# Four reorderings in a one-layer decoder kernel: a first weight split in halves, a unit cut around the transposes, two copies swapped, and an output that is turned to token rows and stored in four pieces

## The chip, the cores and the metric

The kernel runs on one core of a Trainium2 chip. The metric is the device time in microseconds (us) of one execution. The engines are named as in the profile: PE is TensorE's matrix multiplies, PEld its weight loads, DVE VectorE, ACT ScalarE, POOL GpSimd, SP SyncE, which only starts transfers here. A `q` behind an engine's name marks its transfer queue.

## The reference

One decoder layer over 256 tokens of width 1024, all in float32: a hybrid mixer (a gated linear recurrence on 512 channels beside attention with 8 heads on the other 512), cross-attention with 4 heads into 256 memory tokens, and PEER, a mixer that picks for every token 128 of 16,384 single-neuron experts. A final RMSNorm follows.

```python
x = x + mixed @ w_out
x = x + memory_cross_attention(rmsnorm(x, ln_cross_g), rmsnorm(mem, ln_mem_g), w_cq, w_ck, w_cv, w_co)
x = x + peer_ffn(rmsnorm(x, ln_ffn_g), peer_wq, peer_subkeys, peer_u, peer_v)
...
def rmsnorm(x, g):
    xf = x.astype(jnp.float32)
    y = xf * lax.rsqrt(jnp.mean(xf * xf, axis=-1, keepdims=True) + EPS)
    return (y * g.astype(jnp.float32)).astype(x.dtype)
```

## The kernel before

The program for each engine is written out by hand, and the engines meet only through semaphores: each engine runs its list in order, and a wait holds up all that stands behind it on that engine.

**Split products.** Every float32 product is made of three faster ones: a tile is split into a high part (a rounding copy, on ScalarE) and a low part (the original minus the high part, on VectorE), and TensorE adds high x high, high x low and low x high.

**Units.** The dense projections are cut into 38 units of 256 weight columns. For unit `u`, SP loads 1 MB of weights into one of four buffers `wraw`; `w_high(u)` (L495) splits off the high part into one of two buffers `wsp[:, u % 2]`; `w_low(u)` (L856) makes the low part (for two units GpSimd does, L449); TensorE's `unit(u)` (L1349) then runs 48 multiplies over eight chunks of 128 inputs; `take_out(u)` (L508) or a residual addition empties the sums. `w_high(u)` may not overwrite its buffer before unit `u - 2` is done (`s_wmm`), and the multiplies of `u` may not start before `w_low(u)` is done (`s_wl`).

**Norms.** Before the cross-attention (norm 2) and before PEER (norm 3) the rows are scaled token by token into `xs` (L875 on VectorE or L675 on ScalarE), TensorE turns the 16 blocks of 128 x 128 (`transposes`, L1319), `t_high` (L532) copies eight chunks out with the gain as their scale, and `t_low` (L880) makes their low parts, of which the first unit behind the norm needs the first to begin. In `after_norm`, ScalarE makes one half of the weight split for the unit after next (L682) ahead of `t_high` and the other half (L684) behind it. Unit `U_CV3`, the last of the memory values, needs nothing of the norm; it stands ahead of norm 2's transposes.

**Cross-attention.** For each head, TensorE makes the scores (L1445), VectorE takes the maximum and ScalarE the exponentials (`cross_exp`, L615), VectorE divides (L959), TensorE turns the probabilities (L1455), ScalarE copies them out (`probs_t`, L625), TensorE multiplies by the values (`cross_pv`, L1467) into one bank, and ScalarE (`cross_out`, L697) and VectorE (`cross_low`, L1070) take high and low parts out of that bank. `cross_pv(h)` waits until `cross_low(h - 1)` has read the bank.

**PEER.** TensorE goes over all 128 x 128 experts: 128 steps with the rows of `u`, then 128 steps with the rows of `v` (L1603, L1604), both split on the way by ScalarE and VectorE. In the meantime VectorE picks each token's experts, and GpSimd adds the gates into a map in memory by 192 indirect transfers (L462), which the second half reads back (`wblk`) before its first step. 48 tokens go another way, by gathered rows (`acc_s`).

**The end.** The result lies turned: eight chunks `fin[:, c]` of 128 channels by 256 tokens. For the last two of the 128 steps TensorE goes chunk by chunk (`v_chunk`, L1614, six multiplies a chunk). ScalarE had copied the sparse part (L831), VectorE had added the residual (L1298); now VectorE adds the finished sums of each chunk (L1302), ScalarE squares it (L834) and multiplies it by the final gain (L835), and TensorE adds up the squares over the channels by products with a column of ones (`square_sum`, L1620), interleaved with the chunks. After the last: square root (L837, `fin_dev`), reciprocal (L1304, `fin_rec`), a product on TensorE that spreads the reciprocals over all partitions (L1660), eight multiplies on VectorE (L1308), and as each is done a store of 128 KB, by turns on SP's and ScalarE's queue (L405, L840). The host turns the array.

## Time and profile before

| | |
|---|---|
| median of 3 runs | 980.06 us (979.57 to 982.13) |
| profiled execution | 980.02 us, of which the span (first to last event) is 978.2 us |
| busy: PE / DVE / ACT / POOL | 965.0 / 789.3 / 549.8 / 487.7 us |
| mean granted clock of TensorE | 0.997 of full speed |
| moved by transfers | 235.12 MB, mean 240 GB/s |

All times in the rows are from the start of the span. A row of a timeline gives start, length, engine, line, operation, output and input, the count of instructions drawn together, and in brackets how long the engine had stood idle before and what ended that. The ends of multiplies are modelled by the profiler; the starts of weight loads are the firmer mark. The 1.82 us between span and execution time lie outside of what the profile shows.

### The profile page before, as it was taken

The numbers are of one execution on the slowest core, as the hardware profiler recorded it, in microseconds if no ns is written. First come the engines' busy times: TensorE is split into PE (matmuls) and PEld (weight loads), VectorE is DVE, ScalarE is ACT, GpSimd is POOL, SyncE is SP. The second block draws the span as 40 slices with busy tenths as digits, with TensorE's granted clock in tenths as the row PEclk, the third lists the DMA queues.
The fourth block names the chain that finished last, engine by engine and source line by source line (L and its number), as shares of the span: only waits on it lengthen the run. The fifth ranks groups of instructions, "written<-read, shape, count | busy, mean of one in ns | idle before, by whom it ended". The sixth has DMA issues, their size and how long they took to land.

```text
span 978.2 us, 18476 instructions
## 1 busy us (share of the span) xinstructions
PE 965.0 (99%) x7043; PEld 933.4 (95%) x7043; DVE 789.3 (81%) x1543; ACT 549.8 (56%) x979; POOL 487.7 (50%) x315
## 2 busy tenths in 40 slices
PE   8999999999999999999999999999999999999997
PEld 8999899999999999999998888889999999999997
DVE  5758666455999999999988787777899998989894
ACT  6776555545555646455464565546555555555554
POOL 1000001001388888888788888827388863323200
PEclk9999999999999999999999999999999999999998
DMA  9689764524637687878878877869999999999981
GB/s 319 211 295 339 246 228 152 204 87 133 212 55 206 169 212 181 212 171 202 204 197 203 192 174 195 201 195 317 324 356 354 358 361 365 344 353 365 392 287 44
DMA packets 134683, 235.12 MB, mean 240 GB/s; under 512 B 38656, under 2 KB 88576, under 8 KB 134240
## 3 DMA queue, kind: packets, MB, share of 16 engines
q1 hardware_dynamic: 97680, 208.14, 63.1%
q0 software_dynamic: 36224, 25.70, 14.1%
q8 instruction: 29, 0.48, 0.2%
q10 hardware_dynamic: 720, 0.57, 0.2%
q14 instruction: 30, 0.25, 0.1%
HBM read 216.38 MB, written 17.97 MB: 240 GB/s over the span
## 4 chain that ended last, share of the span: by engine, by line
PE 54%; POOL 32%; issue 7%; DVE 3%; DMA 2%; ACT 2%; DVEq 0%; POOLq 0%; ACTq 0%
POOL wmap L462 32%; PE acc L1349 18%; PE acc L1603 11%; PE bank L1603 10%; PE bank L1604 5%; PE acc L1604 5%; DMA wmap<-gate,widx 1%; DVE wsp L856 1%; PE bank L1467 1%; PE bank L1445 1%; PE bank L1378 0%; DMA wblk<-wmap 0%; ACT xt L532 0%; DMA xr<-x 0%; ACT wsp L495 0%
## 5 line engine op out<-in xcount | busy, mean ns | idle before, releaser
L462 POOL DMA_INDIRECT wmap<-gate,widx x192 | 322.3, 1679 | 90.9 <-issue 59.7
L738 ACT ACTIVATE hl<-raw 128x1024 fp32r<-128x1024 f32 x192 | 202.7, 1058 | 82.5 <-PE bank L1569 41.6
L1092 DVE TENSOR_TENSOR hl<-raw,hl 128x1024 fp32r<-128x1024 f32 x99 | 121.0, 1223 | 26.2 <-ACT hl L738 25.9
L1536 PE MATMUL bank<-xt,hl 128*128 128x256 f32 x480 | 135.9, 283 | 0.0
L1537 PE MATMUL bank<-xt,hl 128*128 128x256 f32 x480 | 135.8, 283 | 0.0
L1538 PE MATMUL bank<-xt,hl 128*128 128x256 f32 x480 | 135.7, 283 | 0.0
L485 POOL DMA_INDIRECT vg<-v,idx_v x48 | 74.1, 1544 | 118.8 <-DVE acc_s L1233 98.8
L1099 DVE TENSOR_TENSOR hl<-raw,hl 128x512 fp32r<-128x512 f32 x186 | 119.5, 688 | 17.0 <-ACT hl L738 15.7
L1603 PE MATMUL bank<-whl,hl 128*128 128x416 f32 x380 | 121.0, 368 | 0.7 <-DVE acc L1241 0.7
L1603 PE MATMUL acc<-whl,hl 128*128 128x416 f32 x380 | 121.5, 370 | 0.0
L1349 PE MATMUL acc<-xt,wsp 128*128 128x256 f32 x960 | 119.6, 285 | 1.6 <-DVE xt L880 0.9
L1349 PEld LDWEIGHTS acc<-xt,wsp 128*128 128x128 f32 x960 | 116.6, 191 | 2.7 <-issue 1.5
L856 DVE TENSOR_TENSOR wsp<-wraw,wsp 128x2048 fp32r<-128x2048 f32 x35 | 80.2, 2291 | 47.6 <-ACT wsp L495 47.2
L1568 PE MATMUL bank<-xt,hl 128*128 128x512 f32 x288 | 102.4, 399 | 0.0
L1604 PE MATMUL bank<-whl,hl 128*128 128x208 f32 x380 | 98.0, 258 | 0.0
L1604 PE MATMUL acc<-whl,hl 128*128 128x208 f32 x380 | 97.9, 258 | 0.0
L495 ACT ACTIVATE wsp<-wraw 128x2048 fp32r<-128x2048 f32 x35 | 66.9, 1913 | 53.7 <-PE acc L1349 53.7
L1537 PEld LDWEIGHTS bank<-xt,hl 128*128 128x128 f32 x480 | 92.0, 192 | 0.0
L1538 PEld LDWEIGHTS bank<-xt,hl 128*128 128x128 f32 x480 | 92.0, 192 | 0.0
L1536 PEld LDWEIGHTS bank<-xt,hl 128*128 128x128 f32 x480 | 91.9, 191 | 0.0
L476 POOL DMA_INDIRECT aw_s<-adump,idx_a x48 | 72.3, 1507 | 26.4 <-issue 14.3
L748 ACT ACTIVATE act_w<-bank 128x208 f32<-128x208 f32 x80 | 27.6, 345 | 97.1 <-PE bank L1538 96.7
(284 smaller groups left out, 2253.4 us busy)
## 6 DMA issues: line engine op xcount, KB each, us to landing
raw<-u_t SPq DMA_DIRECT2D x128, 512.0 KB, 4.5
raw<-v SPq DMA_DIRECT2D x128, 512.0 KB, 5.8
wmap<-zeros SPq DMA_DIRECT2D x6, 2048.0 KB, 11.7
wblk<-wmap SPq DMA_DIRECT2D x62, 192.0 KB, 6.0
wraw<-w_in SPq DMA_DIRECT2D x9, 1024.0 KB, 9.3
wraw<-w_pq SPq DMA_DIRECT2D x8, 1024.0 KB, 5.2
wraw<-w_ck SPq DMA_DIRECT2D x4, 1024.0 KB, 8.0
wraw<-w_cv SPq DMA_DIRECT2D x4, 1024.0 KB, 7.7
```

The source lines that it names most:

```text
L462: nc.gpsimd.indirect_dma_start(out=wmap, out_offset=bass.IndirectOffsetOnAxis(ap=set_ranks(widx, k)[:, h, r:r + 1], axis=0), in_=set_ranks ...
L738: nc.scalar.activation(eslot(k, 0, second), raw[:, k // 2, k % 2], ACT.Copy).then_inc(ready, 1)
L856: V.tensor_tensor(wsp[:, u % 2, 1], wraw[:, u % WRAW], wsp[:, u % 2, 0].bitcast(F32), ALU.subtract).then_inc(s_wl, 1)
L1092: V.tensor_tensor(eslot(k, 1, second), raw[:, k // 2, k % 2], eslot(k, 0, second).bitcast(F32), ALU.subtract).then_inc(ready, 1)
L1099: last = V.tensor_tensor(eslot(k, 1, False)[:, q], raw[:, k // 2, k % 2, q], eslot(k, 0, False)[:, q].bitcast(F32), ALU.subtract)
L1349: last = pe.matmul(dst, a, b, start=(c == c0 and n == 0), stop=(c == c1 - 1 and n == 2))
L1536: pe.matmul(dst, uh[:, c], xt[:, c, 0], start=(c == 0), stop=False)
L1537: pe.matmul(dst, uh[:, c], xt[:, c, 1], start=False, stop=False)
L1538: last = pe.matmul(dst, ul[:, c], xt[:, c, 0], start=False, stop=(c == DC - 1))
L1568: pe.matmul(dst, uh[:, c], flat(xt[:, c]), start=(c == 0), stop=False, skip_group_check=True)
L1603: pe.matmul(both, vh[:, q], whole, start=first, stop=False, skip_group_check=True)
L1604: last = pe.matmul(both[:, 0], vl[:, q], whole[:, 0], start=False, stop=False, skip_group_check=True)
```

## The change

1. The weight split of unit 1 is made in two halves on ScalarE and VectorE, each with a semaphore of its own for the first (`s_wh1`, `s_wl1`), and TensorE runs unit 1 in two parts of four chunks each.
2. Unit `U_CV3` is cut: six of its chunks stay ahead of norm 2's transposes, two go behind. In `after_norm` for that unit, `t_high` now comes first and the weight split for the unit after next follows it whole.
3. In the cross-attention, `probs_t` of head 2 and `cross_exp` of head 3 change places on ScalarE.
4. At the end, TensorE no longer sums the squares chunk by chunk: VectorE adds the squares of chunks 0 to 6 into one chunk between its other additions, and TensorE makes two sums (chunk 0, which holds those seven, and chunk 7). ScalarE weights chunks 0 to 5 by the gain, VectorE chunks 6 and 7. TensorE turns the weighted chunks to token rows (`out_rows`: 16 transposes, the first eight as soon as four chunks are weighted). Each token then lies on a partition, so the reciprocal is a scale per partition: ScalarE scales the first 128 tokens, VectorE the second 128, each in two pieces of 128 x 512, and each piece is one store of 256 KB. The spreading product, the eight multiplies and the eight stores of 128 KB go. The output is (256, 1024) rather than (1024, 256); what the host did to turn it goes too.

```diff
--- before.py
+++ after.py
@@ -81,6 +81,8 @@
 HALVES = 0
 WEAVE = 92
 WIDE0 = 80
+RUN = 7
+GAINS = 6
 ROUTE0 = 95
 
 
@@ -103,6 +105,7 @@
         acc_s = at("acc_s", 12 * K, [2, D])
         fin = at("fin", 24 * K, [DC, T])
         ysq = at("ysq", 32 * K, [DC, T])
+        orow = at("orow", 40 * K, [TT, D])
         xr = at("xr", 128 * K, [TT, D])
         xt = at("xt", 136 * K, [DC, 2, T], F32R)
         raw = at("raw", 152 * K, [2, 2, D])
@@ -220,7 +223,9 @@
         s_raw = [sem(f"s_raw{i}") for i in range(4)]
         s_uh, s_ul, s_um, s_ua = (sem(n) for n in ("s_u_high", "s_u_low", "s_u_mm", "s_u_gelu"))
         s_ad, s_ws, s_fma, s_al = (sem(n) for n in ("s_act_dumped", "s_sparse_weights", "s_sparse_fma", "s_al_sums"))
+        s_wh1, s_wl1 = sem("s_w1_first_high"), sem("s_w1_first_low")
         s_rtr, s_xe, s_xa = sem("s_residual_transposed"), sem("s_residual_taken"), sem("s_residual_added")
+        s_run, s_ft, s_fina, s_fgd = sem("s_squares_run"), sem("s_fin_turned"), sem("s_fin_act"), sem("s_fin_gain_dve")
         s_us = sem("s_u_halves_added")
         s_stg, s_sst, s_sbk, s_ix = (sem(n) for n in (
             "s_sparse_staged", "s_sparse_stored", "s_sparse_back", "s_sparse_index"))
@@ -400,11 +405,12 @@
                     sp.dma_start(flat(xr2[:]), xres).then_inc(s_xr2, 16)
                 if j % 2 and (j + 3) // 2 < NWB:
                     weights((j + 3) // 2)
-            for c in range(0, DC, 2):
-                sp.wait_ge(s_fin, c + 1)
-                sp.dma_start(out[P * c:P * c + P, :], fin[:, c]).then_inc(s_out, 16)
-            sp.wait_ge(s_out, 16 * DC // 2)
-            sp.wait_ge(s_outa, 16 * DC // 2)
+            for k in range(2):
+                sp.wait_ge(s_fin, k + 1)
+                q = slice(512 * k, 512 * k + 512)
+                sp.dma_start(out[P:2 * P, q], orow[:, 1, q]).then_inc(s_out, 16)
+            sp.wait_ge(s_out, 16 * 2)
+            sp.wait_ge(s_outa, 16 * 2)
 
 
         @block.gpsimd
@@ -562,7 +568,9 @@
             act.wait_ge(s_wr[0], 16)
             split0(4, 8).then_inc(s_wh, 1)
             t_high(0, "ln_mix", xt, 4, DC)
-            w_high(1)
+            act.wait_ge(s_wr[1], 16)
+            for c0 in range(0, DC, 4):
+                nc.scalar.activation(wsp[:, 1, 0, c0:c0 + 4], wraw[:, 1, c0:c0 + 4], ACT.Copy).then_inc(s_wh1 if c0 == 0 else s_wh, 1)
             act.wait_ge(s_mem, 16)
             for t in range(TT):
                 squares(1, t, mr, kct[:].rearrange("p (t c) n -> p t (c n)", t=TT))
@@ -677,6 +685,10 @@
 
             def after_norm(u, k, gain):
 
+                if u == U_CV3:
+                    t_high(k, gain, xt)
+                    w_high(u + 2)
+                    return
                 act.wait_ge(s_wr[(u + 2) % WRAW], 16 * ((u + 2) // WRAW + 1))
                 act.wait_ge(s_wmm, u + 1)
                 nc.scalar.activation(wsp[:, u % 2, 0, 0:4], wraw[:, (u + 2) % WRAW, 0:4], ACT.Copy)
@@ -709,8 +721,8 @@
             w_high(U_CO + 1)
             cross_exp(2)
             cross_out(1)
+            probs_t(HEADS + 2, 2 * T)
             cross_exp(3)
-            probs_t(HEADS + 2, 2 * T)
             cross_out(2)
             probs_t(HEADS + 3, 2 * T)
             cross_out(3)
@@ -829,15 +841,28 @@
             for c in range(DC):
                 act.wait_ge(s_al, c + 1)
                 nc.scalar.activation(fin[:, c], vbank(c)[:, DT:T + DT], ACT.Copy).then_inc(s_ysp, 1)
-            for c in range(DC):
+            def fin_square(c):
                 act.wait_ge(s_ya, c + 1)
                 nc.scalar.activation(ysq[:, c], fin[:, c], ACT.Square).then_inc(s_fs, 1)
+
+            def fin_gain(c):
                 nc.scalar.activation(fin[:, c], fin[:, c], ACT.Copy, scale=pcol("ln_final", c)).then_inc(s_fg, 1)
+
+            for c in range(DC):
+                fin_square(c)
+                if c in (0, 1, 3, 5):
+                    fin_gain((c + 1) // 2)
+            for c in range(4, GAINS):
+                fin_gain(c)
             act.wait_ge(s_ss, 1)
             nc.scalar.activation(fin_dev, acc[:, 0, 0:TT], ACT.Sqrt, bias=tcol[:, 3:4], scale=1.0 / D).then_inc(s_fd, 1)
-            for c in range(1, DC, 2):
-                act.wait_ge(s_fin, c + 1)
-                act.dma_start(out[P * c:P * c + P, :], fin[:, c]).then_inc(s_outa, 16)
+            act.wait_ge(s_frc, 1)
+            for k in range(2):
+                act.wait_ge(s_ft, 2 * k + 1)
+                q = slice(512 * k, 512 * k + 512)
+                nc.scalar.activation(orow[:, 0, q], acc[:, 2 + k], ACT.Copy, scale=fin_rec[:, 0:1]).then_inc(s_fina, 1)
+                act.wait_ge(s_fina, k + 1)
+                act.dma_start(out[0:P, q], orow[:, 0, q]).then_inc(s_outa, 16)
 
 
         @block.vector
@@ -899,7 +924,10 @@
             dve.wait_ge(s_wh, 1)
             split0(4, 8).then_inc(s_wl, 1)
             t_low(0, "ln_mix", xt, 4, DC)
-            w_low(1)
+            for c0 in range(0, DC, 4):
+                dve.wait_ge(s_wh1 if c0 == 0 else s_wh, 1 if c0 == 0 else 2)
+                V.tensor_tensor(wsp[:, 1, 1, c0:c0 + 4], wraw[:, 1, c0:c0 + 4], wsp[:, 1, 0, c0:c0 + 4].bitcast(F32),
+                                ALU.subtract).then_inc(s_wl1 if c0 == 0 else s_wl, 1)
             for t in range(TT):
                 tile_norm(1, t, mr, mr)
             unit(0)
@@ -1293,19 +1321,36 @@
                     sparse_fma(c)
                     c += 1
             dve.wait_ge(s_xr2, 16)
-            for c in range(DC):
+            def residual_add(c):
                 dve.wait_ge(s_ysp, c + 1)
                 V.tensor_tensor(fin[:, c], fin[:, c], xr2[:, c], ALU.add).then_inc(s_xa, 1)
+
+            for c in range(DC - 1):
+                residual_add(c)
             for c in range(DC):
+                if c == 1:
+                    residual_add(DC - 1)
                 dve.wait_ge(s_xa, c + 1)
                 dve.wait_ge(s_yc, c + 1)
                 V.tensor_tensor(fin[:, c, NS:T], vbank(c)[:, 0:DT], fin[:, c, NS:T], ALU.add).then_inc(s_ya, 1)
+                if 2 <= c < RUN:
+                    dve.wait_ge(s_fs, c)
+                    if c > 2:
+                        dve.wait_ge(s_run, c - 2)
+                    V.tensor_tensor(ysq[:, 0], ysq[:, 0], ysq[:, c - 1], ALU.add).then_inc(s_run, 1)
+            dve.wait_ge(s_fs, RUN)
+            dve.wait_ge(s_run, RUN - 2)
+            V.tensor_tensor(ysq[:, 0], ysq[:, 0], ysq[:, RUN - 1], ALU.add).then_inc(s_run, 1)
+            for c in range(GAINS, DC):
+                dve.wait_ge(s_fs, c + 1)
+                V.tensor_scalar(fin[:, c], fin[:, c], pcol("ln_final", c), None, ALU.mult).then_inc(s_fgd, 1)
             dve.wait_ge(s_fd, 1)
             V.reciprocal(fin_rec, fin_dev).then_inc(s_frc, 1)
-            dve.wait_ge(s_fb, 1)
-            dve.wait_ge(s_fg, DC)
-            for c in range(DC):
-                V.tensor_tensor(fin[:, c], fin[:, c], acc[:, 1, 0:T], ALU.mult).then_inc(s_fin, 1)
+            dve.wait_ge(s_frc, 1)
+            for k in range(2):
+                dve.wait_ge(s_ft, 2 * k + 2)
+                q = slice(512 * k, 512 * k + 512)
+                V.tensor_scalar(orow[:, 1, q], bank[k][:], fin_rec[:, 1:2], None, ALU.mult).then_inc(s_fin, 1)
 
 
         @block.tensor
@@ -1325,6 +1370,11 @@
 
                 if u == 0:
                     pe.wait_ge(s_w0l, 1)
+                elif u == 1:
+                    if part[0] == 0:
+                        pe.wait_ge(s_wl1, 1)
+                    else:
+                        wsplit(pe, u)
                 elif part[0] == 0:
                     wsplit(pe, u)
                     if u >= 2:
@@ -1389,7 +1439,8 @@
             keep_busy(4, acc[:, 3], ident[:])
             unit(0, xt, (s_tl, 0), part=(0, 4))
             unit(0, xt, (s_tl, 0), part=(4, DC))
-            unit(1, xt)
+            unit(1, xt, part=(0, 4))
+            unit(1, xt, part=(4, DC))
             transposes(1, mr)
             unit(2, xt)
             unit(3, xt)
@@ -1433,8 +1484,9 @@
             last.then_inc(s_gmm, 1)
             for u in range(U_OUT + 1, U_CV3):
                 unit(u, mixt)
-            unit(U_CV3, memt)
+            unit(U_CV3, memt, part=(0, 6))
             transposes(2, xs)
+            unit(U_CV3, memt, part=(6, DC))
 
             def cross_scores(h):
                 n = HEADS + h
@@ -1651,15 +1703,22 @@
                 pe.wait_ge(s_ysp, c + 1)
                 v_chunk(KEYS - 2, c)
                 v_chunk(KEYS - 1, c).then_inc(s_yc, 1)
-                if c >= 2:
-                    square_sum(c - 2)
-            square_sum(DC - 2)
+            def out_rows(c0, c1):
+                for t in range(TT):
+                    for c in range(c0, c1):
+                        o = P * (c % 4)
+                        last = pe.transpose(vbank(2 + 2 * t + c // 4)[:, o:o + P], fin[:, c, P * t:P * t + P], ident[:])
+                    last.then_inc(s_ft, 1)
+
+            pe.wait_ge(s_ya, 6)
+            pe.wait_ge(s_fg, 4)
+            out_rows(0, 4)
+            pe.wait_ge(s_run, RUN - 1)
+            square_sum(0)
             square_sum(DC - 1).then_inc(s_ss, 1)
-            pe.wait_ge(s_frc, 1)
-            for t in range(TT):
-                last = pe.matmul(acc[:, 1, P * t:P * t + P], fin_rec[:, t:t + 1].broadcast_to([P, P]), ident[:],
-                                 start=True, stop=True, skip_group_check=True)
-            last.then_inc(s_fb, 1)
+            pe.wait_ge(s_fg, GAINS)
+            pe.wait_ge(s_fgd, DC - GAINS)
+            out_rows(4, DC)
 
 
 def kernel(**inputs):
@@ -1692,8 +1751,8 @@
     sgate = nc.dram_tensor("sgate", (P * NSD, 1), F32, kind="Internal").ap()
     sidx = nc.dram_tensor("sidx", (P * NSD, 1), U32, kind="Internal").ap()
     xres = nc.dram_tensor("xres", (P, DC * T), F32, kind="Internal").ap()
-    out = nc.dram_tensor("out", (D, T), F32, kind="ExternalOutput").ap()
+    out = nc.dram_tensor("out", (T, D), F32, kind="ExternalOutput").ap()
     w = {k: ap[k] for k in ("w_in", "w_ck", "w_cv", "w_out", "w_cq", "w_co", "w_pq")}
     build(nc, ap["x"], ap["mem"], ap["par"], ap["wa"], ap["wx"], w, ap["keys_t"], ap["u_t"], ap["v"], wmap, adump, sgate, sidx, xres, out)
     r = run(nc, [arrays], core_ids=[0])
-    return np.roll(r.results[0]["out"].reshape(D, T), -NS, axis=1).T.reshape(1, T, D)
+    return np.roll(r.results[0]["out"].reshape(T, D), -NS, axis=0).reshape(1, T, D)
```

## Rows read from the trace of the kernel before

**Rows 1.** Waits of TensorE, 260 to 979 us: total, times, longest us
```profile
PE bank L1603 <- DVE acc L1241: 0.7, 1, 0.7
```

**Rows 2.** Timeline of the first two units, ScalarE, VectorE, TensorE's loads
```profile
10.57 5.85 PEld L1349 LDWEIGHTS acc<-xt,wsp 128*128 128x128 f32 x48 [0.22 <-issue]
...
12.92 1.96 ACT L495 ACTIVATE wsp<-wraw 128x2048 fp32r<-128x2048 f32 x1
...
14.91 2.29 DVE L856 TENSOR_TENSOR wsp<-wraw,wsp 128x2048 fp32r<-128x2048 f32 x1 [0.47 <-ACT wsp L495]
...
17.26 5.80 PEld L1349 LDWEIGHTS acc<-xt,wsp 128*128 128x128 f32 x48 [0.84 <-DVE wsp L856]
```

**Rows 3.** Timeline around norm 2: unit U_CV3, transposes, first unit behind
```profile
155.48 5.83 PEld L1349 LDWEIGHTS acc<-wsp,memt 128*128 128x128 f32 x48
...
159.70 1.15 ACT L675 ACTIVATE xs<-xr,stat 128x1024 f32<-128x1024 f32 x1 [0.23 <-DVE stat L872]
161.25 1.77 PEld L1319 LDWEIGHTS bank<-ident,xs 128*128 128x128 f32 x16
...
164.12 11.74 PEld L1349 LDWEIGHTS acc<-xt,wsp 128*128 128x128 f32 x96 [1.09 <-issue]
```

**Rows 4.** Timeline of norm 3, the second eight transposes and what follows
```profile
229.96 0.86 PEld L1319 LDWEIGHTS bank<-ident,xs 128*128 128x128 f32 x8 [1.15 <-DVE xs L875]
...
230.44 3.03 ACT L532 ACTIVATE xt<-bank,pars 128x256 fp32r<-128x256 f32 x8 [0.57 <-PE bank L1319]
...
231.91 8.86 PEld L1349 LDWEIGHTS acc<-xt,wsp 128*128 128x128 f32 x72 [0.22 <-issue]
```

**Rows 5.** Timeline of the cross-attention, heads 2 and 3
```profile
198.64 0.60 PE L1455 MATMUL bank<-ident,pbuf 128*128 128x128 f32 x4
...
199.77 0.47 ACT L615 ACTIVATE pbuf<-bank,stat 128x256 f32<-128x256 f32 x1 [1.94 <-DVE stat L1065]
...
200.69 0.59 ACT L625 ACTIVATE ptr<-bank 128x512 f32<-128x512 f32 x1
...
201.56 2.29 DVE L856 TENSOR_TENSOR wsp<-wraw,wsp 128x2048 fp32r<-128x2048 f32 x1
...
204.00 0.69 DVE L1070 TENSOR_TENSOR oct<-bank,oct 128x512 fp32r<-128x512 f32 x1 [0.15 <-ACT oct L697]
...
204.91 1.61 PEld L1467 LDWEIGHTS bank<-ptr,vc 128*128 128x128 f32 x8
```

**Rows 6.** Waits of GpSimd, 0 to 262 us
```profile
POOL wmap L462 <- DVE widx L1157: 30.8, 1, 30.8
```

**Rows 7.** The chain of work that ended last: start us, us, what
```profile
961.79 2.01 PE acc L1614 x18
```

**Rows 8.** Timeline of the end, from the sixth chunk's addition to the stores
```profile
967.50 0.38 DVE L1302 TENSOR_TENSOR fin<-bank,fin 128x208 f32<-128x208 f32 x1 [0.74 <-PE bank L1614]
...
967.91 0.42 ACT L834 ACTIVATE ysq<-fin 128x256 f32<-128x256 f32 x1 [0.30 <-DVE fin L1302]
...
968.24 0.49 ACT L835 ACTIVATE fin<-fin,pars 128x256 f32<-128x256 f32 x1
...
969.47 0.96 PE L1620 MATMUL acc<-ones,ysq 128*128 128x1 f32 x8
...
971.26 0.26 ACT L837 ACTIVATE stat<-acc,tcol 128x2 f32<-128x2 f32 x1 [0.30 <-PE acc L1620]
...
972.90 2.74 DVE L1308 TENSOR_TENSOR fin<-fin,acc 128x256 f32<-128x256 f32 x8 [1.18 <-PE acc L1660]
973.35 2.32 SPq L405 DMA_DIRECT2D out<-fin  x4
973.68 2.33 ACTq L840 DMA_DIRECT2D out<-fin  x4
```

**Rows 9.** Busy time by stretch: each engine's, then PEclk, transfer share, GB/s
```profile
971.50:972.00 0.50, 0.23 (x1) 0.23 (x2) 0.17 (x1) 0.02 (x1) 0.00 (x0) 0.95 0.00 0
974.50:977.00 2.50, 0.00 (x0) 0.00 (x0) 1.14 (x4) 0.00 (x0) 0.00 (x0) 0.50 1.04 339
```

## The prediction, on record before the change was run

> **What bounds the kernel now.** I read the page first: TensorE is busy almost throughout, so an edit elsewhere counts only where TensorE waits or where the span ends after TensorE's work. Then the waits of TensorE, to find those places; then the timeline at each place the change touches; last the stretches of the end.
>
> The reader should see how few the waits are. Behind the first units, TensorE stands before unit 1's weights (0.84 us by its loads) [rows 2], before the first unit behind norm 2 [rows 3], for a short time in the cross-attention and behind norm 3, and then not until the handover to the second half of PEER, 0.7 us [rows 1]. In all the rest it runs at its own pace, so what is saved early arrives late, unless something with its own clock stands at that handover. There is one candidate, GpSimd's 192 additions into the map, which must be done before the second half begins. But GpSimd's first addition stood waiting for VectorE's routing [rows 6], which follows TensorE's key scores: it starts earlier by what TensorE saves, and then runs at its own pace as before. So both sides of the handover move together.
>
> The end is another matter. From 961.79 us the order is a chain across three engines, and the last 4.85 us, from the first store's issue at 973.35 to the span's end at 978.2, are transfer [rows 8].
>
> **The change, part by part.**
>
> *Unit 1 in halves.* TensorE's loads of unit 0 end at 10.57 + 5.85 = 16.42; unit 1 starts at 17.26, when the 2.29 us subtraction is done. VectorE was free at 14.91 - 0.47 = 14.44 and waited for ScalarE's copy, which began at 12.92 and takes 1.96 [rows 2]. Half of it is done by about 13.9, so the first half of the subtraction (an estimate of 1.2 us) runs from 14.44 to 15.65, before TensorE is free. The second half is done by about 16.9; TensorE needs it only after half of unit 1 (2.9 us). Gain: at most 0.84; a multiply that follows without a pause starts about 0.1 behind its load, so I take 0.75, with 0.6 and 0.84 as ends.
>
> *Unit `U_CV3` cut around the transposes.* Its 48 loads take 161.25 - 155.48 = 5.77, so six chunks (36) take 4.33 and end at 159.81. The first eight of sixteen transposes (1.77 in all) end at 160.70; the others need ScalarE's scaled rows, done at 159.70 + 1.15 = 160.85 [rows 3]. They run from 160.91 to 161.80, the two chunks left (1.44) to 163.24. Is the first operand of the next unit there by then? At norm 3, where ScalarE is also free, the first unit starts 1.95 after the second eight transposes [rows 4]: 162.86. So the unit starts at 163.24, not 164.12: 0.88 earlier; I take 0.85.
>
> What is queued behind: the weight split of the unit after next now waits for `U_CV3` to end (163.3) and for all of `t_high`. `t_high` starts 0.48 behind the transposes and takes 3.03 [rows 4], so to 164.4; the copy (1.96) ends at 166.4, the subtraction (2.29) [rows 2] at 168.7. TensorE wants it at 163.24 + 5.77 = 169.0. It fits by 0.3, and if it doesn't, that much comes off. Ends: 0.6 and 0.9.
>
> *The two copies swapped.* `probs_t` of head 2 could run once TensorE's transposes end at 198.64 + 0.60 = 199.24, but stood behind head 3's exponentials and ended at 201.28. In front of them it ends at about 199.95, and `cross_pv(2)` starts some 0.8 earlier. That isn't kept: `cross_pv(3)` needs `cross_low(2)`, which on VectorE stands behind a weight subtraction of 2.29, and that stands behind head 3's division, which comes 0.1 later because the exponentials start at about 199.9 instead of 199.77. `cross_low(2)` started at 204.00, of which 0.15 was a wait for ScalarE that goes; it then ends near 204.60 instead of 204.69, and `cross_pv(3)`, which TensorE itself delayed to 204.91, starts near 204.66 [rows 5]. Gain 0.25 of the 0.8; the wait moves from head 2 to head 3. Ends: 0 and 0.4.
>
> Front together: 0.75 + 0.85 + 0.25 = 1.85 us.
>
> *The end, up to the first store.* Three chunks of `v_chunk` take 2.01 and end at 963.80 [rows 7], so 0.67 each, without the sums between them: chunk c ends at 962.46 + 0.67c, the last at 967.15, and TensorE is past its loads at 966.9. VectorE now has two things per chunk, the addition (0.38) and the running addition of squares (128 x 256, as L1308, 0.34 each in a row of eight) [rows 8]: 0.72 against TensorE's 0.67, so VectorE sets the pace. Its addition of chunk 2 starts 0.1 behind that chunk, at 963.9; five pairs (chunks 2 to 6) lead to 967.4, chunk 7's addition to 967.75, the last running addition to 968.15. If nothing overlaps from one instruction to the next, 0.42 + 0.38 a pair, it is 968.7. ScalarE is not in the way: up to its last square it has seven squares and four gains, 7 x 0.42 + 4 x 0.49 = 4.9 in full lengths but 4.5 with the overlap shown between L834 and L835 (0.33 from start to start) [rows 8], and its first starts at 962.9. TensorE turns the first four chunks between 967.2 and 968.1, under cover of VectorE's work; without that cover it would cost 0.9.
>
> Then two sums instead of one: two took 0.96, and the root started 0.65 after the last sum's start when that had nothing to wait for; so the root is at 968.2 + 0.48 + 0.65, about 969.3. The reciprocal was ready 0.46 behind the root's start (972.90 - 1.18 = 971.72 against 971.26) [rows 8]: 969.76. The other eight transposes run at the same time (0.9, to 970.1). Gains of chunks 4 to 7 on ScalarE and VectorE are done by 969.1, hidden behind the sums.
>
> What goes: from the reciprocal at 971.72 to the first store's issue at 973.35, the spreading product and the first multiply, 1.63. What comes: one scaled copy of 128 x 512 out of the sum banks, nearest rows 0.59 on ScalarE and 0.69 on VectorE [rows 5]. First issues at 970.40 (ScalarE) and 970.50 (SP); then a second piece on each, issued at about 971.1 (SP) and 971.45 (ScalarE, whose issue of 0.34 stands between its two copies). So the first store starts 2.92 earlier. Ends: 2.2 (968.7 for VectorE and waits of 0.2) and 3.1.
>
> *The stores.* They are not set by the last issue. In 974.50 to 977.00 the transfer engines are full (share 1.04) at 339 GB/s [rows 9], and the 1.05 MB of output takes 3.1 us at that rate, which with the delays at both ends makes the 4.85. The bytes are the same. The first pair (0.52 MB, 1.55 us) is still moving when the second is issued, so there is no gap: first issue to end stays 4.85. The end: 970.43 + 4.85 = 975.28, a gain of 2.92.
>
> **The sum.** The profiled execution, 980.02 us with 1.82 around its span, is 0.04 below the median of the runs. 980.02 - 1.85 - 2.92 = 975.25; I say **975.3 us**.
>
> **A rule of the Trainium skill that speaks against it.** TensorE's granted clock was full until 971.98 (the mean of 0.95 in 971.50 to 972.00) [rows 9], after sums of one column and a wait, and 0.50 thereafter: 1.2 instead of 2.4 GHz. The Trainium skill, TensorE: Matmul & The Clock Gate, Part 4 (PE-mode transpose), says that transposes do not count as busy for the clock the way products do. By that rule the new end, in which the last full products stop at 966.9 and only transposes and thin sums follow, would lose the clock earlier than by the row; its time is the third rival below, 976.2 against 975.3.
>
> **The rivals.**
>
> 1. *The forecast*, 975.3; with its own ends 974.4 to 976.2. Chance 0.52.
> 2. *The last issue decides, not the rate.* Pieces of 2 KB per partition, not 1 KB, might move faster than 339 GB/s. Then the end lies as far behind the last issue as before: 978.2 - (976.01 - 0.34) = 2.53, with 128 KB more (0.39) 2.92, on 971.45: 974.4, so 0.9 earlier: 974.4 us. For it: nothing in the rows but the size; against it the full share. Chance 0.12.
> 3. *The clock falls before the sums.* Sums of 0.96 at half speed cost about 0.9 more, while the transposes behind them still end ahead of VectorE's second piece: 976.2. For it: it did fall behind just such work; against it: in the old end it took until 971.98, 2 us behind the last addition. Chance 0.12.
> 4. *The front gains stop at the handover*, because GpSimd's chain does not move: 1.85 lost, 977.1. For it: TensorE did wait there [rows 1]; against it: what GpSimd's start waited for [rows 6]. Chance 0.12, a quarter of it beyond the bound of 0.3%.
> 5. *VectorE's running addition costs a full round trip each*, 0.25 more on six: 976.8. Chance 0.05.
> 6. *The other side: the stores fall to a slow rate.* Each piece writes half of every 4 KB row of the output, where the old stores wrote one whole block. If 1.05 MB took 3.1 + 4.77 = 7.9 us or more, a rate below 133 GB/s, the whole gain would be gone; below 97 GB/s the kernel would be slower by 0.3% (983.0). Nothing in the rows shows stores of this form; 339 GB/s is the nearest. Chance 0.05.
>
> About 0.02 is left for what I don't see, at no change.
>
> **How the numbers follow.** A measurement of this kernel can tell about 0.3%, 2.94 us: faster is below 977.1, slower above 983.0. Faster: 0.52 + 0.12 + 0.12 + 0.03 + 0.04 = 0.83. Within: 0.09 + 0.01 + 0.01 + 0.02 = 0.13. Slower: 0.04. The range reaches from just below rival 2 to just above rival 4, with some room for the spread of the runs (979.57 to 982.13): 973.9 to 977.3.
>
> **What would show it.** Right: unit 1's loads start near 16.4; the first unit behind norm 2 about 1.6 earlier than before, with no wait of its successor; TensorE's wait in the cross-attention before `cross_pv(3)`; GpSimd's first addition and the handover both about 1.85 earlier; the root near 967.5, the first store near 968.6, the span's end near 973.4. Wrong: a wait of VectorE before the running additions, PEclk of 0.5 before the root, a new wait of TensorE at the handover, or stores that take much more or less than 4.85 us from first issue to end.

## The result, and the profile after

| | before | after |
|---|---|---|
| median | 979.57 us (978.93 to 982.13, 6 runs) | 974.42 us (973.53 to 975.87, 6 runs) |
| profiled execution | 980.02 us, span 978.2 | 973.53 us, span 971.6 |

The ratio is 0.994, with an interval of 0.9927 to 0.9953 (the two medians stand as 0.9947 to 1): faster by more than the 0.3% that can be told. Taken on 979.57 the ratio gives 973.7 us, just below the low end of the predicted range (973.9); 975.3 was 0.9 above the measured median.

**Where the 6.6 us between the two spans came from.** I cut both traces at four marks: unit 0's first weight load, the first load of PEER's first half, the first load of the chunks at the end, the first store's issue. Before them, the rows of before that are not shown above (timelines; the second is VectorE's, the others TensorE's):

```profile
284.64 0.19 PEld L1536 LDWEIGHTS bank<-xt,hl 128*128 128x128 f32 x1
...
650.37 1.03 DVE L1221 TENSOR_TENSOR act_w<-act_w,wblk 128x384 f32<-128x384 f32 x2 [2.17 <-DMA wblk<-wmap]
...
656.70 0.19 PEld L1603 LDWEIGHTS bank<-whl,hl 128*128 128x128 f32 x1 [0.98 <-DVE acc L1241]
...
657.24 0.19 PEld L1603 LDWEIGHTS acc<-whl,hl 128*128 128x128 f32 x1 [0.24 <-ACT act_s L753]
...
961.53 0.41 PEld L1614 LDWEIGHTS acc<-whl,hl 128*128 128x128 f32 x3
...
971.77 1.09 PE L1660 MATMUL acc<-ident,stat 128*128 128x128 f32 x4 [0.55 <-DVE stat L1304]
```

| stretch | before | after | saved |
|---|---|---|---|
| unit 0's first load to PEER's first load | 284.64 - 10.57 = 274.07 | 282.31 - 10.63 = 271.68 | 2.39 |
| on to the first load of the chunks | 961.53 - 284.64 = 676.89 | 957.97 - 282.31 = 675.66 | 1.23 |
| on to the first store's issue | 973.35 - 961.53 = 11.82 | 967.05 - 957.97 = 9.08 | 2.74 |
| on to the span's end | 978.2 - 973.35 = 4.85 | 971.6 - 967.05 = 4.55 | 0.30 |

The start (10.57 against 10.63) takes 0.06 back: 6.60 together. The second line is the surprise: the change touches nothing there. It arose at the handover: TensorE's first load of the second half comes 653.91 - 284.64 = 369.27 behind PEER's first load in before and 651.57 - 282.31 = 369.26 after, and the two waits of before in the rows above, 0.98 and 0.24, are 1.22.

The timeline of the first units after, answering [rows 2]:

```profile
10.63 11.60 PEld L1399 LDWEIGHTS acc<-xt,wsp 128*128 128x128 f32 x96 [0.22 <-issue]
...
12.97 2.06 ACT L573 ACTIVATE wsp<-wraw 128x1024 fp32r<-128x1024 f32 x2
...
14.42 2.35 DVE L929 TENSOR_TENSOR wsp<-wraw,wsp 128x1024 fp32r<-128x1024 f32 x2
```

Both units' 96 loads are now one row without a pause: 11.60, where before they took 17.26 + 5.80 - 10.57 = 12.49. Saved: 0.89.

The timeline around norm 2, answering [rows 3], TensorE's loads, then ScalarE and VectorE:

```profile
160.05 0.86 PEld L1364 LDWEIGHTS bank<-ident,xs 128*128 128x128 f32 x8 [0.19 <-ACT xs L683]
160.87 1.50 PEld L1399 LDWEIGHTS acc<-wsp,memt 128*128 128x128 f32 x12
162.29 11.59 PEld L1399 LDWEIGHTS acc<-xt,wsp 128*128 128x128 f32 x96
...
160.52 3.03 ACT L538 ACTIVATE xt<-bank,pars 128x256 fp32r<-128x256 f32 x8 [0.53 <-PE bank L1364]
163.39 1.96 ACT L501 ACTIVATE wsp<-wraw 128x2048 fp32r<-128x2048 f32 x1
...
165.39 2.29 DVE L881 TENSOR_TENSOR wsp<-wraw,wsp 128x2048 fp32r<-128x2048 f32 x1 [0.76 <-ACT wsp L501]
```

The last twelve loads of `U_CV3` cover norm 2, and the next unit follows without a wait at 162.29, which is 151.66 behind unit 0's first load, where it was 153.55: 1.89, so 1.00 more than unit 1 gave. The weight split ends at 165.39 + 2.29 = 167.68 and its unit starts near 168.1: no wait there. The 96 loads take 11.59 for 11.74, another 0.15.

The timeline of the cross-attention, answering [rows 5]:

```profile
197.31 0.60 ACT L633 ACTIVATE ptr<-bank 128x512 f32<-128x512 f32 x1 [1.45 <-PE bank L1507]
...
199.59 2.28 DVE L881 TENSOR_TENSOR wsp<-wraw,wsp 128x2048 fp32r<-128x2048 f32 x1
201.79 0.69 DVE L1098 TENSOR_TENSOR oct<-bank,oct 128x512 fp32r<-128x512 f32 x1
...
202.59 1.59 PEld L1519 LDWEIGHTS bank<-ptr,vc 128*128 128x128 f32 x8 [0.51 <-issue]
```

`cross_pv(3)` now waits 0.51 for `cross_low(2)`, which stands right behind a weight subtraction of 2.28. (The row names no releaser; the experiment with `cross_low` ahead shows it.) Its start is 191.96 behind unit 0's first load, before 194.34: 2.38, of which 0.34 arose here.

Where the handover had a wait of 0.7 [rows 1], the waits of TensorE from 260 us on show only one, at the end. The timeline of VectorE shows why the handover is clean:

```profile
PE acc L1710 <- ACT fin L849: 0.4, 1, 0.4
```

```profile
646.83 0.56 DVE L1249 TENSOR_TENSOR act_w<-act_w,wblk 128x384 f32<-128x384 f32 x1 [0.50 <-DMA wblk<-wmap]
```

VectorE waited 0.50 for `wblk`, the first blocks of the map, in before 2.17; in before its list was late by that at the last sums (L1241), which must be read from the bank before TensorE's second half may use it, and TensorE stood from 655.72 to 656.70.

The timeline of the end, answering [rows 8], and the stretches, answering [rows 9]:

```profile
960.92 0.42 DVE L1340 TENSOR_TENSOR ysq<-ysq 128x256 f32<-128x256 f32 x1 [0.20 <-ACT ysq L846]
...
964.14 0.43 DVE L1343 TENSOR_TENSOR ysq<-ysq 128x256 f32<-128x256 f32 x1
...
964.85 0.95 PE L1672 MATMUL acc<-ones,ysq 128*128 128x1 f32 x8
...
965.84 0.26 ACT L858 ACTIVATE stat<-acc,tcol 128x2 f32<-128x2 f32 x1 [0.40 <-PE acc L1672]
...
966.13 0.60 PE L1710 MATMUL bank<-ident,fin 128*128 128x128 f32 x4
966.13 0.17 DVE L1348 RECIPROCAL stat<-stat 128x2 f32<-128x2 f32 x1 [1.03 <-ACT stat L858]
966.33 0.69 ACT L863 ACTIVATE orow<-acc,stat 128x512 f32<-128x512 f32 x1 [0.23 <-PE acc L1710]
966.33 1.41 DVE L1353 TENSOR_SCALAR orow<-bank,stat 128x512 f32<-128x512 f32 x2
967.05 0.37 ACTq L865 DMA_DIRECT2D out<-orow  x1
967.11 1.00 SPq L411 DMA_DIRECT2D out<-orow  x2
...
968.18 0.34 ACTq L865 DMA_DIRECT2D out<-orow  x1
```

```profile
967.00:967.50 0.50, 0.00 (x0) 0.00 (x0) 0.50 (x2) 0.05 (x2) 0.00 (x0) 1.00 0.00 0
...
968.50:970.50 2.00, 0.00 (x0) 0.00 (x0) 0.00 (x0) 0.00 (x0) 0.00 (x0) 0.50 1.03 380
```

TensorE's last transposes end at 966.73 and its granted clock is still full at 967.50. The stores move at 380 GB/s, where 339 was shown before.

### The profile page after: what moved, and what is told of

Its sections match the earlier page's. It is cut to its first block, busy times and chain, and to the rows that moved or that the text cites. A ratio compares the mean times of both kernels' runs of the same rounds, so it can differ in the third digit from the quotient of the medians.

```text
span 971.6 us, 18460 instructions
## 1 busy us (share of the span) xinstructions
PE 961.6 (99%) x7031; PEld 931.1 (96%) x7031; DVE 790.6 (81%) x1546; ACT 550.5 (57%) x979; POOL 486.8 (50%) x315
## 4 chain that ended last, share of the span: by engine, by line
PE 97%; ACT 1%; DVE 1%; DMA 0%; issue 0%; ACTq 0%; DVEq 0%
PE acc L1399 23%; PE acc L1655 11%; PE bank L1655 11%; PE bank L1620 9%; PE bank L1589 8%; PE bank L1588 8%; PE bank L1590 8%; PE bank L1656 5%; PE acc L1656 5%; PE bank L1621 5%; PE bank L1573 1%; PE bank L1497 1%; PE bank L1364 1%; PE bank L1519 1%; PE bank L1428 0%; DMA xr<-x 0%
## 5 line engine op out<-in xcount | busy, mean ns | idle before, releaser
L468 POOL DMA_INDIRECT wmap<-gate,widx x192 | 319.1, 1662 | 90.3 <-issue 59.2
L491 POOL DMA_INDIRECT vg<-v,idx_v x48 | 76.9, 1602 | 118.1 <-DVE acc_s L1261 97.8
L881 DVE TENSOR_TENSOR wsp<-wraw,wsp 128x2048 fp32r<-128x2048 f32 x34 | 77.9, 2291 | 46.8 <-ACT wsp L501 46.4
```

The lines of the kernel that those rows point to most:

```text
L468: nc.gpsimd.indirect_dma_start(out=wmap, out_offset=bass.IndirectOffsetOnAxis(ap=set_ranks(widx, k)[:, h, r:r + 1], axis=0), in_=set_ranks ...
L881: V.tensor_tensor(wsp[:, u % 2, 1], wraw[:, u % WRAW], wsp[:, u % 2, 0].bitcast(F32), ALU.subtract).then_inc(s_wl, 1)
```

## The experiments

**Each half of the change alone.** One kernel holds parts 1 to 3 and the old end, the other the new end and the old front.

```diff
 # the front alone, against the changed kernel
-            for k in range(2):
-                act.wait_ge(s_ft, 2 * k + 1)
...
+            for c in range(1, DC, 2):
+                act.wait_ge(s_fin, c + 1)
+                act.dma_start(out[P * c:P * c + P, :], fin[:, c]).then_inc(s_outa, 16)
 # the end alone, against the changed kernel
-            unit(1, xt, part=(0, 4))
-            unit(1, xt, part=(4, DC))
+            unit(1, xt)
...
-            unit(U_CV3, memt, part=(0, 6))
+            unit(U_CV3, memt)
             transposes(2, xs)
-            unit(U_CV3, memt, part=(6, DC))
```

> Only the three edits of the front (unit 1 in halves, unit U_CV3 cut, the two copies swapped), with the old end. Theory (a wait of varying length at the handover stands in both kernels, and the edits save a fixed amount): first weight load of PEER's first half 2.3 us earlier than before; median about 2.3 us below before, with the same spread of some 3 us. Rival (the edits make GpSimd's chain itself faster for good): GpSimd's chain of 192 transfers near 377 us as in the changed kernel, and 3.5 us below before.

> Only the new end, with the old front. Theory: 3.0 us below before; 13.6 us from the first weight load of the last two steps to the span's end, against 16.7 before. GpSimd's chain and the handover as chance has it, between no wait and 3 us. Rival: the handover's wait stays near 1.2 us in all runs since nothing ahead of it changed.

Measured: front alone 977.74 us (975.79 to 979.94, 8 runs), ratio to before 0.9982 [0.997, 0.9994]; end alone 977.68 us (976.55 to 979.06, 11 runs), ratio 0.9981 [0.9972, 0.999]. Two timelines: of the front alone TensorE's spreading product in its old end; of the end alone, in the second half, ScalarE's split of a row block of `v` and TensorE's loads:

```profile
967.92 0.71 PE L1677 MATMUL acc<-ident,stat 128*128 128x128 f32 x4 [0.55 <-DVE stat L1314]
```

```profile
788.38 1.06 ACT L743 ACTIVATE hl<-raw 128x1024 fp32r<-128x1024 f32 x1 [3.31 <-remote]
...
789.72 0.19 PEld L1638 LDWEIGHTS acc<-whl,hl 128*128 128x128 f32 x1 [1.14 <-issue]
```

The front alone lies 2.14 below the median of before beside it (979.88), near the 2.3 of the theory and not the 3.5 of its rival. The end alone lies 2.20 below, where 3.0 was expected, and its fastest run is only 1.88 below before's fastest (978.43): a miss.

The front's fixed part is there whole: its PEER begins 271.68 behind unit 0's first load, as in the changed kernel, and that of the end alone 274.03, as in before. The new end takes 8.85 from the chunks' first load to the first store, the old one 11.19 in the kernel with the front alone. There the spreading product took 0.71, in before 1.09: in before the clock had fallen just then [rows 9], so 0.38 of before's 11.82 belong to that one execution. And the end alone lost time in the second half: from that half's first load to the chunks it took 963.28 - 653.84 = 309.44, the changed kernel 957.97 - 651.57 = 306.40. Its longest pause is the 1.14 above, behind ScalarE's wait of 3.31 ahead of a split of rows of `v`; the profile calls what ended that wait only "remote", so late rows are likely there and not shown. So executions differ not only at the handover. Without these 3.0 the profiled execution would have taken some 975.6 (an estimate), and none of the 11 came so low; why is open.

**Eight of GpSimd's 192 transfers left out**, in before and in the changed kernel. Both leave out the gates of the last routing head of tokens 128 to 255, so GpSimd is done early and the handover can't wait for it.

```diff
 # GpSimd's loop; the counts that SP and GpSimd then wait for shrink with it
-                for h in range(h0, h1):
+                for h in range(h0, min(h1, PH - t)):
...
```

> The kernel before without the last 8 of GpSimd's 192 transfers into the map (the eighth head of tokens 128 to 255 is left out, so their result lacks it). Theory: GpSimd ends 15 us earlier, the handover has no wait, and all runs lie close together near the fastest of before (978.9), the median 0.6 us or more below before. Rival (the handover's wait isn't GpSimd's): median and spread as before.

> The changed kernel without the same 8 transfers (the same head left out). Theory: runs close together near the fastest of the changed kernel (973.5), so 5.4 us below the one before without them: what the change saves for good. Rival (the handover's wait is saved by the change itself): the difference between the two is only 4.2 us.

Measured: 978.49 us (978.39 to 979.84, 11 runs) and 973.53 us (973.36 to 974.13, 5 runs). The difference is 4.96, between the 5.4 of the theory and the 4.2 of the rival. What is left out narrowed both kernels: before's own 25 runs beside them spread from 978.43 to 981.86 with a median of 979.88, those without the eight stay within 1.45 us of their fastest. So the change itself is worth about 5.0 us, and in before some 1.4 us of the median are waits that come and go. In before's profile without the eight, the stretch from PEER's first load to the chunks takes 960.35 - 284.68 = 675.67, the changed kernel's 675.66: the 1.23 of the table is gone without the change, by the shorter chain alone.

The groups of GpSimd from 250 us to the handover (busy us, mean ns, idle before) show the coming and going, of before, of the changed kernel, and of the next experiment's first kernel:

```profile
L462 POOL DMA_INDIRECT wmap<-gate,widx x192 | 322.3, 1679 | 90.9 <-issue 59.7 <-DVE widx L1157 30.8 <-DMA wmap<-gate,widx 0.3
```

```profile
L468 POOL DMA_INDIRECT wmap<-gate,widx x192 | 319.1, 1662 | 90.3 <-issue 59.2 <-DVE widx L1185 30.8 <-DMA wmap<-gate,widx 0.3
```

```profile
L468 POOL DMA_INDIRECT wmap<-gate,widx x192 | 322.0, 1677 | 91.2 <-issue 60.0 <-DVE widx L1185 30.8 <-DMA wmap<-gate,widx 0.3
```

The same 192 transfers take 3 us more or less. Of the twelve profiles with all of them, ten show 319.1 to 319.4 us, and the two with 322 are the two in which TensorE waited at the handover for the last sums. From its first start to its last the chain takes 639.87 - 259.10 = 380.77 in before and 633.75 - 256.77 = 376.98 in the changed kernel, 3.8 less.

**More margin for VectorE.** First `cross_low(2)` ahead of the weight subtraction; then besides that the second pair of the first `v` weights off VectorE's list ahead of the last sums, once put behind the loop, once into its last two steps. In both, ScalarE's high parts of that pair move along, and so does the load of the map's fourth pair.

```diff
 # cross_low ahead
-            unit(U_CQ + 3)
             cross_low(2)
+            unit(U_CQ + 3)
 # lighter handover, first form: VectorE
                 if j == KEYS - 4:
-                    for p in range(2):
-                        weigh(p)
+                    weigh(0)
...
+            weigh(1)
             split_low(3, s_vl, (s_vh, 4), second=True)
+            a_low(1)
 # second form: VectorE, in the loop
+                if j == KEYS - 2:
+                    weigh(1)
...
+                if j == KEYS - 1:
+                    a_low(1)
```

> The changed kernel with one more exchange on VectorE: cross_low of head 2 ahead of the weight subtraction for the unit after next, behind which it stood. Theory (that subtraction is what took most of the copies' exchange): TensorE's wait of 0.5 us ahead of cross_pv of head 3 goes, cross_pv(3) starts near 202.1 instead of 202.6, and PEER's first weight load comes 0.5 us earlier (281.8), with no new wait at the unit that needs the subtraction. Rival (cross_pv(3) waits for ScalarE's copies of heads 2 and 3): nothing moves.

> As cross_low_first, and at the handover VectorE weighs one pair of steps instead of two ahead of the last sums of the first half; the second pair, its high and low parts and the reading of the fourth pair come later. Theory (chance waits at the handover come from VectorE standing before the map's first blocks): the median lies nearer to the fastest runs, 973.3 or less, 0.5 to 1 us below cross_low_first; the fastest runs are the same as those of cross_low_first. Rival (the spread comes from the rows of v landing late in the second half): median and spread as cross_low_first.

> The changed kernel with VectorE's list ahead of the last token sums lightened once more, without the wait that the first attempt brought: cross_low(2) stands ahead of the low half of the weights of the fourth unit from U_CQ, the pair's second softmax weights come at the end of the step in which the loop's last head product is issued (its low halves behind that step's running sum, its high halves at ScalarE's end of it), and the fourth row group's weights only behind the row load that they are for. Theory (in the changed kernel the margin between VectorE's list and the last GpSimd rows decides, and the first attempt lost its gain to a fixed wait of TensorE for the weights that it had moved too late): no wait of TensorE at L1655 or L1656 unless GpSimd's last rows come over 1 us later than in the profile of the changed kernel; the fastest runs near 972.9 us (0.6 below 973.5, what cross_low ahead gives), and the median nearer to them than that of the changed kernel beside it to its own fastest. Rival (the waits of some executions come from late rows of v in the second half): the fastest runs are 0.6 lower as well, and the median lies no nearer to them than in the changed kernel.

> The changed kernel itself once more, beside the lighter one on the same chip. Both theories: median 973.5 to 974.4 us as in the runs shown with the result, fastest 973.4 to 973.6; what differs between the theories is only how far its median lies above its fastest run, 0.3 to 0.9 us.

Measured: `cross_low` ahead 974.33 us (972.98 to 977.34, 6 runs); the first lighter form 973.87 (973.69 to 975.03, 5 runs); the second 973.56 (972.89 to 978.13, 6 runs); the changed kernel beside the last 975.30 (973.45 to 978.59, 8 runs). TensorE's waits from 260 us on, of `cross_low` ahead, then of the first lighter form:

```profile
PE bank L1655 <- DVE acc L1269: 0.7, 1, 0.7
```

```profile
PE acc L1656 <- DVE whl L1242: 0.7, 1, 0.7
```

`cross_low` ahead brings PEER 0.58 earlier (271.10 behind unit 0's first load), and its profile met the long GpSimd chain: the 0.58 was eaten and more. The first lighter form traded that wait for a fixed one, for the weights that it makes too late: its fastest run is 0.7 above that of `cross_low` ahead. The second has neither, and its fastest run is the 972.9 that was expected. But it has runs of 975.70 and 978.13 too, which speaks for the rival.

**The second form and the changed kernel once more**, to tell edit from chance.

> The lighter kernel (cross_low ahead, second pair of weights off VectorE's list ahead of the last token sums) once more, beside the changed kernel, to see whether the 1.7 us between their medians was the edit or chance. Theory (the edit gives VectorE margin at the handover, on top of a fixed 0.6): fastest near 972.9, median 0.6 to 1.7 below that of the changed kernel beside it, and in its profile no wait of TensorE between the halves. Rival (only the 0.6 is real, and executions over 975 us, of which the changed kernel had five of fourteen, come from waits inside the second half, which the edit does not touch): fastest the same, executions over 975 us as often as in the changed kernel.

> The changed kernel a third time, as partner of the lighter one. Both theories: fastest 973.4 to 973.6 us, median 973.5 to 975.3, some executions 2 us and more above the fastest.

Measured: 973.62 us (972.81 to 976.00, 5 runs) and 974.43 us (973.45 to 975.19, 5 runs). The profile of the lighter kernel happened to be one with a span of 974.1, 3.0 longer than the one before, so it shows where the time goes. First the waits of TensorE's loads from 260 us on, then ScalarE, VectorE and the loads at the longest of them:

```profile
PEld acc L1659 <- DVE hl L1122: 2.1, 4, 1.0
PEld acc L1659 <- DVE hl3v L1122: 0.6, 2, 0.4
```

```profile
821.88 1.06 ACT L751 ACTIVATE hl<-raw 128x1024 fp32r<-128x1024 f32 x1 [1.58 <-DMA raw<-v]
...
822.97 1.23 DVE L1122 TENSOR_TENSOR hl<-raw,hl 128x1024 fp32r<-128x1024 f32 x1 [2.12 <-ACT hl L751]
...
826.48 1.22 DVE L1122 TENSOR_TENSOR hl<-raw,hl 128x1024 fp32r<-128x1024 f32 x1
...
827.75 0.19 PEld L1659 LDWEIGHTS acc<-whl,hl 128*128 128x128 f32 x1 [1.02 <-DVE hl L1122]
```

The handover is clean in both. In the long one TensorE's loads wait six times in the second half for VectorE's low parts of the rows of `v`, 2.7 us together. At the longest, ScalarE had waited 1.58 for a row block, VectorE 2.12 for ScalarE, and VectorE's list did not catch up: its next low part, from 826.48 to 827.70, came too late for TensorE. How long ScalarE waits for rows in all doesn't tell such an execution from a good one. Its waits in the long one, in the short one (both from 660 to 950 us) and in the changed kernel's profile (655 to 955), which has no pause of TensorE there:

```profile
ACT hl L751 <- DMA raw<-v: 30.3, 31, 4.0
ACT hl3v L751 <- DMA raw<-v: 17.7, 20, 2.5
```

```profile
ACT hl3v L751 <- DMA raw<-v: 17.1, 13, 2.4
ACT hl L751 <- DMA raw<-v: 16.6, 14, 3.1
```

```profile
ACT hl L750 <- DMA raw<-v: 30.4, 30, 4.0
ACT hl3v L750 <- DMA raw<-v: 21.8, 15, 2.4
```

They are 48.0, 33.7 and 52.2 us. So late rows stand at the head of the pause shown, but rows as late on the whole can also pass without harm.

The theory that the handover's margin decides falls as far as the lighter kernel goes: three of its 11 executions are over 975 us, of the changed kernel's 19 seven. What it keeps is 0.6 us in the fastest run (972.81 against 973.45) and about 1.0 in the median over all (973.61 against 974.62), of which 0.58 is the fixed part of `cross_low` and the rest may be chance.

**The stores.** Eight stores of 128 KB with 1 KB per partition, and four of 256 KB that each fill one whole block of a differently ordered output.

```diff
 # 1 KB per partition: SP's stores, ScalarE's likewise
-                sp.dma_start(out[P:2 * P, q], orow[:, 1, q]).then_inc(s_out, 16)
+                for n in range(2):
+                    q = slice(512 * k + 256 * n, 512 * k + 256 * n + 256)
+                    sp.dma_start(out[P:2 * P, q], orow[:, 1, q]).then_inc(s_out, 16)
 # whole blocks: SP's stores, ScalarE's likewise
-                sp.dma_start(out[P:2 * P, q], orow[:, 1, q]).then_inc(s_out, 16)
+                sp.dma_start(out[P * (2 + k):P * (3 + k), :], orow[:, 1, q]).then_inc(s_out, 16)
```

> The changed kernel with each of its four stores cut in two of 256 columns, so that each partition sends 1 KB pieces, as in the kernel before, 8 stores of 128 KB. Theory (the size of the piece sets the rate): transfers at about 339 GB/s instead of 383, from first issue to the span's end 4.85 us instead of 4.58. Rival (the rate is set by something else in the old end): 383 GB/s and 4.58 us, or more only by the two further issues.

> The changed kernel with an output of four blocks of 128 x 512, so that each of the four stores writes one whole block of 256 KB instead of half of 128 rows; the host puts the blocks side by side. Theory (writing halves of 4 KB rows costs nothing): 4.58 us from first issue to the end, as in the changed kernel. Rival (halves of rows cost): shorter by 0.2 us or more.

Measured: 976.15 us (974.14 to 977.21, 4 runs) and 974.37 us (973.60 to 976.32, 4 runs). A stretch of each while the queues are full:

```profile
969.00:971.00 2.00, 0.00 (x0) 0.00 (x0) 0.00 (x0) 0.00 (x0) 0.00 (x0) 0.90 1.04 340
```

```profile
968.50:970.50 2.00, 0.00 (x0) 0.00 (x0) 0.00 (x0) 0.00 (x0) 0.00 (x0) 1.00 1.03 382
```

With 1 KB pieces the rate is that of before, 340 GB/s, and first issue to end is 972.3 - 967.21 = 5.1, of which the rate explains 0.3 against the changed kernel's 4.55; the last store is also issued later. With 2 KB pieces the rate is 380 to 382 whether a store writes half rows or a whole block. So the rate goes with the size of the piece, and writing halves of 4 KB rows costs nothing that shows. That it is the piece and not the whole store, 128 KB against 256 KB, is not shown: the two went together in every run. The last stretch ran at full granted clock, the changed kernel's at half, and the rates are the same.

## Why the prediction was right and wrong

**Unit 1**: right, 0.89 for 0.75, just above the upper end of 0.84. I had taken 0.1 off for the start of a multiply behind its load; the loads, which I measured by, run on without a gap.

**Norm 2**: right in mechanism and under-sized: 1.00 for 0.85, above the upper end of 0.9, and 0.15 more that was not in the sum. Before, the unit behind the norm started as soon as the first chunk was there and then, on its first pass over the eight chunks, went at the pace of `t_low`, 3.23 for eight chunks, 0.40 each, where TensorE needs 0.36. With `U_CV3`'s tail in front, `t_low` has a lead. The successor fits, as worked out.

**Copies swapped**: right, 0.34 for 0.25, and the wait moved to `cross_pv(3)` as said; `cross_low` ahead of the subtraction then takes that wait away and 0.58 more is kept. Front: 2.39 for 1.85.

**The end up to the first store**: 2.74 for 2.92. From the chunks' first load, the last running addition was to end at 968.15 - 961.53 = 6.62 and ended at 964.57 - 957.97 = 6.60; the root was to start at 7.8 and started at 7.87; the first issue was to come at 8.87 and came at 9.08. Half of the 0.2 is the scaled copy, 0.69 on ScalarE where the nearest row was 0.59, and half stood already behind the root. That the running addition ended so near is in part luck: one took 0.42 where 0.34 was put in, and the first waited 0.20 for ScalarE's square, but a pair took 0.61 to 0.71 by overlap where the sum had 0.72. Against an old end without the fall of the clock the saving is 11.19 - 8.85 = 2.34 in the two halves run alone and 11.44 - 9.08 = 2.36 in the two kernels with eight transfers fewer; the rest belongs to before's profile.

**The stores**: the step that "first issue to end stays 4.85" failed by 0.30: the stores in pieces of 2 KB move at 380 GB/s, 1.05 MB in 2.8 us and not 3.1. Rival 2 had that mechanism, in part: it gave 0.9, because it let the last issue decide, but the transfers remain the limit.

**The handover**: this is the step that failed, and it is the largest part of the miss. "So both sides of the handover move together" holds (GpSimd still waits 30.8 for VectorE's routing, as in [rows 6], and its first transfer came 259.10 - 256.77 = 2.33 earlier). But the sum starts from the time of before's profile, 980.02, and takes nothing off for the wait in [rows 1]: it carries that wait over into the changed kernel as a fixed part. By TensorE's loads it was 1.22, not 0.7, and it came from one execution in which GpSimd's chain was 3.8 us longer; with eight transfers fewer neither kernel shows it. A profile of 980.02 beside a median of 980.06 looked typical, while undisturbed executions of before take 978.4. Which waits the other executions of before held is not shown, since only one is profiled.

**The sum.** The forecast, 975.25, stands 1.72 above the changed kernel's profiled execution of 973.53: 1.23 by the handover, 0.54 by the front and 0.30 by the stores, less 0.18 by the end up to the first store, 0.06 by the start and 0.11 by what lies outside the span (1.82 before, 1.93 after). That it is only 0.9 above the measured median is luck: other executions of the changed kernel hold waits that the sum didn't have. What the change itself saves was forecast at 4.77 and came near, but with errors that cancel: the front and the stores were put too low by 0.54 and 0.30, the end, against an old end without the fall of the clock, too high by 2.92 - 2.36 = 0.56. In rows it is 2.39 + 2.74 + 0.30 = 5.43 with before's fall of the clock and about 5.0 without; the two kernels with the early GpSimd differ by 4.96. The remainder up to the profiles' 6.6 belongs to before's one profile.

**The other rivals.** The clock did not fall before the sums (1.00 up to 967.50, behind all of TensorE's work), so the Trainium skill's rule that transposes do not count as busy the way products do (TensorE: Matmul & The Clock Gate, Part 4, PE-mode transpose) decided nothing in this end. In the old end the mean of 0.95 in [rows 9] puts the fall at 971.95 rather than 971.98, which changes nothing. The front's gains did not stop at the handover. The running additions took 0.42 to 0.43 each, and only the first had a wait. The stores of half rows are not slow.

**What stays open.** Why GpSimd's chain is 3.8 us longer in some executions, and why TensorE pauses in the second half in some. With eight transfers left out none of 16 executions was more than 1.5 us above its fastest, which speaks for a part of GpSimd's transfers in it; but the lighter kernel shows such pauses with a clean handover and a short chain. Transfers are busy 0.96 to 1.03 of the time there in the long profile and 0.97 to 1.03 in the short one, so little may be needed; what is late first was not found.

## What to carry to other kernels

Before a wait in one profile goes into a sum, ask whether an engine with a varying pace of its own ends it; if so it is a chance with a spread, and the fixed part is read between marks that such a wait can't touch, from one fixed event to the next. Where a reorder removes a wait, look for what then waits for the next thing in line on the same engine: moving one short operation, `cross_low(2)`, ahead of a long subtraction brought 0.58, the swap that uncovered it 0.34. A tail of stores is shortened by an earlier issue (2.74 here) and a little more by larger pieces per partition (0.30).

## What the runs showed of the hardware that was not expected

- Stores of 256 KB with 2 KB per partition moved at 380 to 382 GB/s with full queues, of 128 KB with 1 KB at 339 to 342.
- The same 192 indirect transfers on GpSimd took 319.1 to 319.4 us of busy time in ten profiles and 322.0 to 322.3 in two, which made the chain from first to last start 3.8 us longer (before against the changed kernel).
- A spreading product of four small multiplies took 0.71 us, and 1.09 when the granted clock fell within it.
